# Earlier issue of ring loads, later waits and a new order of logarithms, SiLU and rotary work in a bidirectional hybrid encoder layer

**Trace summary.** The page is one execution under the profiler, slowest core; times in us unless marked ns, Lnnn a source line. Parts: engine busy times, 40 slices in busy tenths (PEclk is TensorE's granted clock), DMA queues, the critical chain, the costliest instruction groups (busy, mean ns, idle before and its releaser), DMA issues.

```text
span 3134.9 us, 45693 instructions; the slowest of 8 cores (3115.2 to 3134.9 us)
## 1 busy us (share of the span) xinstructions
PE 2590.2 (83%) x13737; PEld 1263.9 (40%) x13960; DVE 1645.0 (52%) x3563; ACT 1262.8 (40%) x2182; POOL 159.1 (5%) x347
## 2 busy tenths in 40 slices
PE   3778788688968896979698979897889788987988
PEld 1344445334434443434343434343444344433443
DVE  1666665545545464546354735463646264626463
ACT  3556655434233433433243324332433243324331
POOL 1111010000000000000000000000000000000000
PEclk9888888789978898789878986999799969996999
DMA  8777878622442244134513351335133503450332
GB/s 184 144 157 156 165 154 156 205 95 108 155 161 84 106 159 171 56 120 146 196 41 135 131 211 41 133 133 211 35 134 139 212 22 127 148 187 25 138 135 89
DMA packets 68359, 415.74 MB, mean 133 GB/s; under 512 B 8071, under 2 KB 8071, under 8 KB 37020
## 3 DMA queue, kind: packets, MB, share of 16 engines
q1 hardware_dynamic: 59356, 355.11, 31.9%
q0 software_dynamic: 8768, 57.71, 10.8%
HBM read 407.48 MB, written 75.03 MB: 154 GB/s over the span
## 4 chain that ended last, share of the span: by engine, by line
PE 71%; DVE 9%; issue 7%; DMA 6%; ACT 5%; POOL 1%; DVEq 0%; SPq 0%; ACTq 0%; POOLq 0%
PE ps L405 39%; PE ps L412 10%; PE ps L750 10%; PE ps L602 2%; DMA sb_wring<-wscr 2%; PE ps L475 2%; PE ps L473 2%; DMA sb_wring<-mscr 2%; PE ps L617 1%; PE ps L460 1%; ACT sb_HG L800 1%; DMA sb_H<-x 1%; PE ps L420 1%; DVE sb_H L1377 1%; PE ps L449 1%
## 5 line engine op out<-in xcount | busy, mean ns | idle before, releaser
L405 PE MATMUL ps<-sb_nT,sb_wring 128*128 128x512 bf16 (+1 forms) x4873 | 1148.7, 394 | 110.5 <-DMA sb_wring<-wscr 72.1
L405 PEld LDWEIGHTS ps<-sb_nT,sb_wring 128*128 128x128 bf16 x4992 | 502.6, 102 | 726.6 <-issue 210.3
L784 ACT ACTIVATE sb_ntok<-sb_H 128x1024 bf16<-128x1024 f32 x130 | 137.5, 1058 | 538.4 <-DVE sb_H L1470 271.1
L750 PE MATMUL ps<-sb_wring,sb_X 128*128 128x512 bf16 x1376 | 304.4, 379 | 1.7
L1047 ACT ACTIVATE sb_PF<-ps,sb_par 128x512 f32<-128x512 f32 x176 | 136.8, 777 | 392.3 <-PE ps L405 389.9
L412 PE MATMUL ps<-sb_wring,sb_nT 128*128 128x512 bf16 (+1 forms) x1241 | 280.0, 378 | 7.6 <-ACT sb_nT L789 5.4
L1443 DVE SCALAR_TENSOR_TENSOR sb_PF<-ps,sb_par,sb_PF 128x511 f32<-128x511 f32 x176 | 131.9, 750 | 196.9 <-ACT sb_PF L1047 196.9
L750 PEld LDWEIGHTS ps<-sb_wring,sb_X 128*128 128x128 bf16 x1408 | 137.3, 98 | 167.2 <-issue 2.2
L1076 DVE SCALAR_TENSOR_TENSOR sb_ntok<-sb_H,sb_ss,sb_G 128x1024 bf16<-128x1024 f32 x96 | 123.0, 1282 | 153.1 <-POOL sb_ss L1495 142.9
L1085 DVE TENSOR_TENSOR_SCAN sb_HG<-sb_con,sb_HG 128x512 f32<-128x512 f32 x64 | 78.2, 1223 | 215.4 <-ACT sb_HG L800 215.3
L1493 POOL TENSOR_SCALAR sb_ss<-sb_ss 128x1 f32<-128x1 f32 x131 | 38.6, 295 | 2874.7 <-ACT sb_ntok L784 2874.6
(11 more groups left out here) (161 smaller groups left out, 3264.2 us busy)
## 6 DMA issues: line engine op xcount, KB each, us to landing
sb_wring<-wscr SPq DMA_DIRECT2D x160, 1024.0 KB, 5.0
sb_wring<-wscr SPq DMA_DIRECT2D x80, 768.0 KB, 5.5
sb_H<-x SPq DMA_DIRECT2D x64, 512.0 KB, 10.1
sb_wring<-mscr SPq DMA_DIRECT2D x32, 1024.0 KB, 5.5
wscr<-wall POOLq DMA_DIRECT2D x20, 1024.0 KB, 16.8
out<-sb_H POOLq DMA_DIRECT2D x32, 512.0 KB, 14.4
sb_wring<-wall POOLq DMA_DIRECT2D x11, 1024.0 KB, 12.2
ntscr<-sb_nT SPq DMA_DIRECT2D x8, 1024.0 KB, 14.9
```

Of the source, the lines that this page charges most:

```text
L405: ins = pe.matmul(ps[:, 0:N], wt[:, o:o + 128], rhs(k), start=(k == 0), stop=(k == nk - 1))
L750: ins = pe.matmul(ps[b][:, :], X1[:, jf, b * 128:(b + 1) * 128], wt[:, (jf % 8) * 512:(jf % 8 + 1) * 512], start=(jf == 0), stop=(jf == JF ...
L784: act.activation(M.ntok[:, i % 2, :], src, AF.Square, scale=1.0 / 32, accum_out=M.ss[:, i % 8:i % 8 + 1]).then_inc(M.event("sq", *nid), 1)
```

**Old kernel.**

| what | value |
| --- | --- |
| time, median of 3 runs (lowest to highest) | 3140.93 us (3138.72 to 3142.62) |
| the profiled execution: time, span of its slowest core | 3136.43 us, 3134.9 us |
| spans of the 8 cores | 3115.2 to 3134.9 us |
| mean granted TensorE clock | 0.873 to 0.876 |
| busy: TensorE, VectorE, ScalarE, GpSimd | 2590.2, 1645.0, 1262.8, 159.1 us |
| chain that ended last, by engine | PE 71%, DVE 9%, issue 7%, DMA 6%, ACT 5%, POOL 1% |

**Computes.**

```python
n = rms_norm(h)
q_r, fz_f, fz_b, i_r, g_r, q_a, k_a, v_a, gate_r, gate_a = split(n @ w_in)
f = lb + (1 - lb) * sigmoid(fz)                  # forget gate, one per direction
o = gla_chunkwise(silu(q_r), 1-f_f, log f_f, i_r) + the same backwards with f_b
y_rec = (rms_norm_per_head(o) * silu(g_r)) @ w_br_rec
y_att = window_gqa_sink(rope(q_a), rope(k_a), v_a) @ w_br_att     # |i-j| <= 128
h = h + (sigmoid(gate_r) * y_rec + sigmoid(gate_a) * y_att) @ w_out
h = h + memory_cross_attention(rms_norm(h), rms_norm(mem))        # 4 heads, 256 memory rows
u, g = split(rms_norm(h) @ w_up)
h = h + (silu(depthwise_conv3(g)) * u) @ w_down
return rms_norm(h)
```

**Change tried.** On SyncE, the loads of fzf and gr of the next tile go ahead of the load into X1 that awaits the last down projection. On TensorE, the waits for M0 and M1 go from ahead of the output projection to ahead of their first reader, and in the first pass the transposes of the keys of a tile go behind the forget projection of the next. On ScalarE, the logarithms of the second pass go ahead of the SiLU of gr. On VectorE, the rotary work of the queries goes between the heads of the decay work. At the start, identity, gains and x are loaded ahead of the other constants, and GpSimd's fills go behind its weight loads.

```diff
 def pe_program(M):
+    def k_tr(s):
+        ...the four transposes of kT, moved...
     for s in range(NT):
         ...
         if s:
+            k_tr(s - 1)
             kt_tr(s - 1)
             chunk_in(s - 1, 0)
         ...
-        ps = begin(DENSE, "kT", s)[:, :].bitcast(BF16)
-        for i in range(4):
-            pe.wait_ge(*M.at("krope", s, i))
-            ins = pe.transpose(ps[:, i * 128:(i + 1) * 128], M.qtok[:, s % 2, i * 128:(i + 1) * 128], M.identb[:])
-        ins.then_inc(M.full("kT", s), 1)
+    k_tr(q)
     kt_tr(q)
 ...
         n0, wo0 = weights("wo0")
         n1, wo1 = weights("wo1")
-        m0, M0 = weights("M0")
-        m1, M1 = weights("M1")
 ...
         tr(("n2", t, 1), ALL8)
+        m0, M0 = weights("M0")
+        m1, M1 = weights("M1")
+        mem_w = (M0, M1)
         mem_s(0)
 def act_program(M):
-    act.wait_ge(*M.at("const"))
     for b in range(4):
         x_square(0, b)
+    act.wait_ge(*M.at("const"))
 ...
             tanh_f(s, hd)
         if s:
+            k_evict(s - 1)
             s16(s - 1, 0)
 ...
             tanh_f(q, hd)
-        for hd in range(4):
-            act.wait_ge(*M.full_at("gr", t, hd))
-            act.activation(X1[:, OG0 + hd, :], M.ps("gr", t, hd)[:, :], AF.Silu).then_inc(M.evicted("gr", t, hd), 1)
         if t == 0:
             act.wait_ge(*M.at("vo_st0"))
         for hd in range(4):
             log_f(q, hd)
+        for hd in range(4):
+            act.wait_ge(*M.full_at("gr", t, hd))
+            act.activation(X1[:, OG0 + hd, :], M.ps("gr", t, hd)[:, :], AF.Silu).then_inc(M.evicted("gr", t, hd), 1)
         exps(q)
 def dve_program(M):
-        for hd in range(4):
-            decayed(q, hd)
-        for b in range(4):
-            ...rotary of the queries of block b...
+        rope_at = {1: (0,), 2: (1,), 3: (2, 3)}
+        for hd in range(4):
+            decayed(q, hd)
+            for b in rope_at.get(hd, ()):
+                q_rope(b)
         ktok_evict(q)
 def pool_program(M):
-    ...fills of onesV, carry, U, V...
     ...weight loads of the first pass, rstd of the first tile...
+    ...fills of onesV, carry, U, V...
 def sp_program(M):
+    ...x and gains ahead of most of the constants...
 ...
             sp.dma_start(out=M.PF[:, 0:4, :], in_=M.ob_d[t + 1]).then_inc(M.landing("ob_ld", t + 1), 16)
-            ring_to(b0 + np_)
+            ring_to(b0 + np_ + 2)
             sp.wait_ge(*M.at(f"sq_st{(NT - 2 - t) % 2}", NT - 2 - t))
             for b in range(4):
                 sp.wait_ge(*M.full_at("dn", t, 1, b))
             sp.dma_start(out=M.X1[:, 4:8, :], in_=M.sqs_d[t + 1]).then_inc(M.landing("sq_ld", t + 1), 16)
```

More of the change, by code:

```diff
@@ L481, in chunk @@
         chunk_out(q, ci)
+    def k_tr(s):
+        ps = begin(DENSE, "kT", s)[:, :].bitcast(BF16)
+        for i in range(4):
+            pe.wait_ge(*M.at("krope", s, i))
+            ins = pe.transpose(ps[:, i * 128:(i + 1) * 128], M.qtok[:, s % 2, i * 128:(i + 1) * 128], M.identb[:])
+        ins.then_inc(M.full("kT", s), 1)
     pe.wait_ge(*M.at("identb"))
@@ L681, in mem_s @@
             pe.wait_ge(*M.evicted_at("tr", "n2", t, b))
-            for hp, wt in ((0, M0), (1, M1)):
+            for hp, wt in enumerate(mem_w):
                 toks(lambda k: nT[:, k, b * 128:(b + 1) * 128], wt, 512, ALL8, ("ms", t, b, hp))
@@ L831, in x_square, with k_evict @@
         square(("n1", s, b), M.H[:, b, :])
-    act.wait_ge(*M.at("const"))
+    def k_evict(s):
+        act.wait_ge(*M.full_at("kT", s))
+        tok0 = (NT - 1 - s) * T
+        act.copy(M.KT[:, tok0:tok0 + T], M.ps("kT", s)[:, :].bitcast(BF16)[:, 0:512]).then_inc(M.evicted("kT", s), 1)
     for b in range(4):
         x_square(0, b)
+    act.wait_ge(*M.at("const"))
     act.wait_ge(*M.at("lb_d"))
@@ L901, in act_program @@
         exps(s)
-        act.wait_ge(*M.full_at("kT", s))
-        tok0 = (NT - 1 - s) * T
-        act.copy(M.KT[:, tok0:tok0 + T], M.ps("kT", s)[:, :].bitcast(BF16)[:, 0:512]).then_inc(M.evicted("kT", s), 1)
     q = NT - 1
@@ L908, in act_program @@
     VmT = M.P[:, 4:8, :].rearrange("p a t -> p (a t)")
+    k_evict(q)
     s16(q, 0)
@@ L1183, in rope @@
         return ins, t1, PF[:, 5, 256:256 + 16 * nh].rearrange("p (h c) -> p h c", c=16), dv[:, :, 0:16]
+    dve.wait_ge(*M.at("ident_ld"))
+    dve.tensor_copy(M.identb[:], M.cs("ident")).then_inc(M.event("identb"), 1)
+    dve.wait_ge(*M.at("gain_ld0"))
+    for b in range(4):
+        scaled(("n1", 0, b), M.H[:, b, :], M.G[:, GMIX, :])
     dve.wait_ge(*M.at("con_ld"))
-    dve.tensor_copy(M.identb[:], M.cs("ident")).then_inc(M.event("identb"), 1)
     dve.tensor_copy(M.bandb[:, 0, :], M.cs("band_prev"))
     dve.tensor_copy(M.bandb[:, 1, :], M.cs("band_next"))
-    dve.wait_ge(*M.at("gain_ld0"))
     dve.wait_ge(*M.at("const"))
-    for b in range(4):
-        scaled(("n1", 0, b), M.H[:, b, :], M.G[:, GMIX, :])
     dve.wait_ge(*M.at("par_ld"))
@@ L1286, in dve_program, with q_rope @@
                 dve.wait_ge(*M.at(f"gain_ld{i}"))
-        for hd in range(4):
-            scan(q, hd)
-        centre(q)
-        for hd in range(4):
-            decayed(q, hd)
-        for b in range(4):
+        def q_rope(b):
             dve.wait_ge(*M.full_at("qa", t, b))
@@ L1303, in dve_program @@
             dve.tensor_tensor(out, t1, t2, ALU.add).then_inc(M.event("qrope", t, b), 1)
+        for hd in range(4):
+            scan(q, hd)
+        centre(q)
+        rope_at = {1: (0,), 2: (1,), 3: (2, 3)}
+        for hd in range(4):
+            decayed(q, hd)
+            for b in rope_at.get(hd, ()):
+                q_rope(b)
         ktok_evict(q)
@@ L1503, in pool_program @@
     pool.memset(M.sm[:, 48:49], EPS)
[L1504 to L1508, removed]
+    pool.memset(M.sm[:, 49:50], -0.5).then_inc(M.event("half"), 1)
+    pool.wait_ge(*M.at("half"))
     for i, (name, L) in enumerate(P1_SLOTS):
@@ L1513, in pool_program @@
         rstd(("n1", 0, b))
+    pool.memset(M.onesV[:], 1.0 / 128)
+    pool.memset(M.carry[:], 0.0)
+    pool.memset(M.U[:], 0.0)
+    pool.memset(M.V[:], 1.0).then_inc(M.event("const"), 1)
     casts = 0
@@ L1574, in x_rows @@
         return M.x_d[r0:r0 + 128, :]
+    ident = slice(CON_AT["ident"][0], CON_AT["ident"][0] + 128)
     sp.dma_start(out=M.H[:, 0, :], in_=x_rows(0, 0)).then_inc(M.landing("x_ld0", "x", 0), 16)
-    sp.dma_start(out=M.con[:], in_=M.con_d).then_inc(M.landing("con_ld"), 16)
     sp.dma_start(out=M.G[:, GMIX, :], in_=M.gain_d[GMIX:GMIX + 1, :].partition_broadcast(128)).then_inc(M.landing("gain_ld0"), 16)
+    sp.dma_start(out=M.con[:, ident], in_=M.con_d[:, ident]).then_inc(M.landing("ident_ld"), 16)
     for b in range(1, 4):
         sp.dma_start(out=M.H[:, b, :], in_=x_rows(0, b)).then_inc(M.landing(f"x_ld{b}", "x", 0), 16)
+    rest = CON_AT["ident"][0]
+    sp.dma_start(out=M.con[:, 0:rest], in_=M.con_d[:, 0:rest]).then_inc(M.landing("con_ld"), 16)
+    sp.dma_start(out=M.con[:, rest + 128:NCON], in_=M.con_d[:, rest + 128:NCON]).then_inc(M.landing("con_ld"), 16)
     sp.dma_start(out=M.par[:], in_=M.par_d).then_inc(M.landing("par_ld"), 16)
```

**Predicted.** TensorE was taken to bound the kernel, with the change acting where it stands still. Boundaries (112 and 5 us), M0 and M1 (40 and a few) and key transposes (15 to 20) sum to about 175 us: 2965 us, range 2925 to 3015.

**After the run.** The kernel now needs 6.0% less time.

The ratio of the changed kernel's time to that of the kernel before is 0.940, with a 95% interval of 0.932 to 0.948. The profiled execution took 2944.23 us, with spans of 2932.8 to 2942.6 us. (The median of all four timed runs, 3021.6 us, includes two in which one half of the chip ran at a lower granted clock; the ratio leaves them out.)

What follows compares the result with a forecast made beforehand.

Steps and rivals of the forecast that it cites:

- the wait and what follows it: At tile boundaries, TensorE's 8 us wait for fzf goes; scan, exponentials, decay and rotary work follow the logarithms in series.
- Seven boundaries: Query transposes come 32 us behind the down projection, 16 less at each tile boundary: 112 us, and 5 us in the first tile.
- Logarithms ahead of SiLU: At the boundary, logarithms begin some 17 us earlier; about 2.5 us of SiLU and two 1.28 us table loads give part back.
- The rotary work between the decay heads: At the boundary, VectorE stays the limit for 11 us of decay and rotary work, now interleaved; no separate saving given.
- The wait for M0 and M1: Ahead of the output projection, 56.1 us in eight tiles; about 2 us each remains for merged gates, 40 us go.
- Key transposes: In the first pass they cost 46.1 us; decay work behind them then ends last, so 15 to 20 us saved.
- The start: At the kernel's beginning, the reordered loads and fills were counted as zero gain.
- Clock: With the M0 and M1 wait gone, a few us more saved because the clock does not sag.
- The danger named: At the boundary, earlier loads and SiLU only move the wait to VectorE's decay chain, delaying bank releases: 3150 us; slower 0.02.

**Why the prediction was right.**

The forecast was 2965 us, some 175 us less; by the ratio it became 2952 us, 188 us less.

**The main cause is the boundary between tiles, and in it the place of two loads in SyncE's list.** The weights that open a tile, fzf (forget gate) and gr (gate of the recurrence's output), had stood behind a load that awaits the last down projection, though their slots in the ring come free earlier. With them ahead, TensorE goes from the down projection into the next tile without a stop. With this undone alone the changed kernel lost 75 us of its 188, and with this alone put into the kernel before, that kernel gained 75 us. The query transposes, which came 48.3 us behind the down projection, come 36.7 us behind it with the early loads alone and 31.7 us with the whole change; the forecast was 32 us.

**The forecast counted the wait and what follows it, and that was right.** Seven boundaries at 16 us each were predicted; 16.6 us were measured at one of them and 16.8 us in the mean of seven. The early loads give 11.6 us of this: a wait of some 9 us, and 2.5 us because the matmuls behind the wait ran at a lower granted clock. With the loads late, 32 matmuls took 9.44 us, without the wait 6.92 us; the first dozen ran at a granted clock of 0.51, those behind them at 1.00, with the DMA engines equally busy (0.98 and 1.03). The new order of logarithms and SiLU gives the other 5.0 us.

**Logarithms ahead of SiLU: right in sign, larger than one boundary shows.** SiLU must wait for the gr matmuls, the logarithms don't. The price is SiLU's work and two table loads of 1.28 us on the way to the exponentials, 4.7 us together (1454.80 to 1459.47). With SiLU put back first the boundary took 5.0 us more and a tile 7.0 us more; the other 2 us go with a granted clock of 0.86 instead of 1.00 in the gates behind it. The Trainium skill, "ScalarE: Activation LUTs", section "Table sets: the hidden batching unit", says that one set holds both logarithm and exponential, so that these two in a row need a single load. The trace agrees: with SiLU first no load stands between them, and with SiLU between them 16 more loads are there in eight tiles.

**The rotary work between the decay heads** was not given a price of its own, rightly: put back behind them, a tile took 0.6 us more on the profiled core and 0.9 us in the mean of eight cores. VectorE's 11 us of decay and rotary work are one sum in either order.

**The wait for M0 and M1**, the memory attention's folded key weights, was forecast rightly in its parts and in its total. The forecast was that a wait of about 2 us for the merged gates would remain in each tile, and that 40 us plus a little clock would go. The wait for the load was 56.1 us in eight tiles; 19.4 us for the gates remain, 2.4 us a tile, so 36.7 us of standing went. The 47 matmuls behind it take 10.9 us in the mean instead of 12.8 us, because the granted clock sags less: 15 us in eight tiles. About 0.6 us a tile is given back in the gates ahead of it. That leaves 5.8 us a tile, 46 us; with the wait put back alone the kernel took 47 us more.

**Key transposes:** 15 to 20 us were forecast; the size was right, the way to it only in part. Up to the end of the first pass's last recurrence the changed kernel's trace is 22.6 us shorter (538.25 to 515.64 us). With the transposes put back alone, the four cores that ran that stretch at the granted clock of the kernel before (0.86 to 0.87) ended the first pass at 534.5 to 539.1 us, where the kernel before ended it at 530.9 to 538.0 us and the changed one at 509.3 to 515.4 us. By the ratio the transposes cost 13 us, with intervals that overlap. The forecast took the gain for standing that goes. But TensorE's wait of 46 us for the keys was never worth 46 us: 22.6 us of waiting came up at the forget projection, whose PSUM banks the rotary work must free, and 13.6 us at a bank that the tanh must free. In the mean of eight cores TensorE's standing in the first pass fell by 10.3 us (145.1 to 134.8), and its busy time by 11.2 us (388.5 to 377.3) over the same number of recorded matmuls, at a granted clock of 0.88 to 0.90 instead of 0.86 to 0.87. So half of this gain is clock, which the forecast had not counted here.

**The start** was counted as zero. The first projection begins at 55.17 us instead of 53.41 us, and at 68 us the two kernels stand level. It wasn't tried alone, but with it in place and the key transposes put back, the first pass was as long as before.

**Clock.** The forecast added "a few" us for it. TensorE's busy time fell by 46.9 us over the same recorded matmuls, a quarter of the gain in the profile. About 15 us of this are the first 47 matmuls of the eight output projections, about 15 us the fzf and gr matmuls at seven boundaries (63 of them took 15.5 to 16.8 us before and 14.0 us after), and 18 us the first pass of the profiled cores (390.2 to 372.1 us). The forecast's sum is 13 us short of the ratio. This term is large enough for that, but the ratio's own interval is 25 us to either side, so which term was short isn't shown.

**The danger named** was that the earlier work would only move the wait to VectorE's decay chain. It didn't: TensorE's wait for the queries at that boundary fell from 15.0 us to 10.0 us while its load wait of 8.6 us went. With the loads late again, the wait for the queries stayed at 10.0 us and 9.2 us for the load came on top.

Taken one by one, the parts cost 11.6 (loads), 6.0 (M0 and M1), 7.0 (logarithms) and 0.6 us (rotary work) of a tile, 25.2 us, where the whole is 22.2 us. The 3 us of overlap aren't resolved; the granted clock behind the boundary alone moved a tile by some 2 us between two runs.

**What to carry to other kernels.**

Read a queue's list for loads that stand behind an unrelated wait: their price is the wait, the chain that begins with it, and the matmuls at the lower clock after it. Place a wait at its first reader, and look at what ends last there once it is gone, since that is what remains. Where an engine must work in a fixed order, put what starts the longest chain first, and count the table loads that the new order adds.

**What the runs showed of the hardware that was not expected.**

In the 36 us of attention behind the query transposes the granted clock stayed near its lower level, 1.2 GHz: 0.55 with TensorE busy for 35.23 of 36.00 us in the changed kernel, 0.55 in the kernel before and 0.50 with SiLU first. The idle stretch ahead of it was 10 us, 15 us and 15 us, so a shorter one didn't help there. What would bring these stretches to the full clock wasn't tried.

Equal work behind equal waits also got different clocks. Behind the same 3.8 us wait for the gated heads, the gates ran at 1.00 in the changed kernel and at 0.86 in the run with SiLU first. This moved a tile by some 2 us, and it limits how finely a single edit here can be priced.
